# GpSimd takes two products of the compressed branch, and the first block's attention evicts before it looks for maxima

**Profiler page.** The page is one execution under the profiler, slowest core; times in us unless marked ns, Lnnn a source line. Parts: engine busy times, 40 slices in busy tenths (PEclk is TensorE's granted clock), DMA queues, the critical chain, the costliest instruction groups (busy, mean ns, idle before and its releaser), DMA issues.

```text
span 1890.5 us, 28094 instructions
## 1 busy us (share of the span) xinstructions
PE 1835.7 (97%) x10354; PEld 1463.3 (77%) x10354; DVE 1121.3 (59%) x1627; ACT 659.7 (35%) x1146; POOL 1530.4 (81%) x1093
## 2 busy tenths in 40 slices
PE   8998899999999999988999999999999999999997
PEld 6776678888888877766888888888877777778885
DVE  4778865574366456888546415767846667650342
ACT  4356652110011232767321001123556665640112
POOL 8993569988888898715998878988799998689994
PEclk9999999999999999999999999999999999999999
DMA  5251023443344223300234333532223333323231
GB/s 200 79 162 40 13 68 110 135 132 101 100 134 123 89 79 104 120 13 24 89 102 145 121 95 106 153 116 77 89 84 87 97 85 93 83 77 101 89 100 45
DMA packets 68690, 182.53 MB, mean 97 GB/s; under 512 B 23888, under 2 KB 24144, under 8 KB 68432
## 3 DMA queue, kind: packets, MB, share of 16 engines
q1 hardware_dynamic: 60480, 154.48, 26.3%
q10 hardware_dynamic: 8080, 26.32, 4.4%
HBM read 178.67 MB, written 2.10 MB: 96 GB/s over the span
## 4 chain that ended last, share of the span: by engine, by line
PE 78%; DVE 8%; POOL 6%; issue 4%; ACT 3%; DMA 0%; SPq 0%; POOLq 0%; DVEq 0%; ACTq 0%
PE PS L454 23%; PE PS L458 23%; PE PS L457 23%; POOL w_lo L2325 3%; DVE work L1887 2%; POOL w_hi L2320 2%; POOL w_hi L2318 1%; PE PS L997 1%; DVE PS L1842 1%; ACT work L1282 1%; PE PS L690 1%; PE PS L586 1%; PE PS L918 1%; PE PS L955 1%; ACT work L1304 1%
## 5 line engine op out<-in xcount | busy, mean ns | idle before, releaser
L2325 POOL TENSOR_TENSOR w_lo<-raw,w_hi 128x256 fp32r<-128x256 f32 (+2 forms) x606 | 786.3, 1297 | 64.9 <-ACT w_hi L1389 16.8
L454 PE MATMUL PS<-a_hi,w_hi 128*128 128x512 f32 x1168 | 462.8, 396 | 5.6 <-POOL w_lo L2325 5.0
L458 PE MATMUL PS<-a_hi,w_lo 128*128 128x512 f32 x1168 | 455.5, 390 | 0.0
L457 PE MATMUL PS<-a_lo,w_hi 128*128 128x512 f32 x1168 | 455.5, 390 | 0.0
L2318 POOL TENSOR_SCALAR w_hi<-raw 128x512 fp32r<-128x512 f32 x226 | 372.4, 1648 | 100.8 <-PE PS L454 84.7
L2320 POOL TENSOR_TENSOR w_hi<-raw,const 128x1024 fp32r<-128x1024 f32 (+1 forms) x192 | 339.6, 1769 | 100.9 <-PE PS L454 95.2
L454 PEld LDWEIGHTS PS<-a_hi,w_hi 128*128 128x128 f32 x1168 | 219.5, 188 | 62.2 <-issue 8.4
L458 PEld LDWEIGHTS PS<-a_hi,w_lo 128*128 128x128 f32 x1168 | 219.7, 188 | 46.7
L457 PEld LDWEIGHTS PS<-a_lo,w_hi 128*128 128x128 f32 x1168 | 219.8, 188 | 44.7 <-issue 0.7
L454 PE MATMUL PS<-b_hi,w_hi 128*128 128x512 f32 x552 | 222.1, 402 | 3.4 <-ACT zs L1462 2.9
L457 PE MATMUL PS<-b_lo,w_hi 128*128 128x512 f32 x552 | 215.2, 390 | 0.0
(11 more groups left out here) (343 smaller groups left out, 2687.4 us busy)
## 6 DMA issues: line engine op xcount, KB each, us to landing
raw<-weights SPq DMA_DIRECT2D x278, 512.0 KB, 3.5
work<-mod_w ACTq DMA_DIRECT2D x24, 512.0 KB, 3.5
work<-cmp_w ACTq DMA_DIRECT2D x4, 1024.0 KB, 7.2
proj<-cmp_w ACTq DMA_DIRECT2D x4, 1024.0 KB, 5.6
bias<-rpb SPq DMA_DIRECT2D x256, 12.0 KB
rgw<-rgw ACTq DMA_DIRECT2D x8, 256.0 KB, 2.7
out<-xc SPq DMA_DIRECT2D x8, 256.0 KB, 2.6
const<-const SPq DMA_DIRECT2D x1, 1436.5 KB, 15.1
```

Of the source, the lines that this page charges most:

```text
L454: ins = nc.tensor.matmul(out, wh, hi, start=start, stop=False)
L457: nc.tensor.matmul(out, wh, lo, start=False, stop=False)
L458: return nc.tensor.matmul(out, wl, hi, start=False, stop=stop)
L2325: ins = G.tensor_tensor(w_lo[:, r, k, :], raw[:, r, k, :], w_hi[:, r, k, :].bitcast(F32), ALU.subtract)
```

**Starting point.**

| what | us |
|---|---|
| median of 3 runs | 1894.14 (1894.01 to 1894.18) |
| the profiled execution's own time | 1893.17 |
| its span | 1890.5 |
| PE busy | 1835.7 (97%) |
| DVE busy | 1121.3 (59%) |
| ACT busy | 659.7 (35%) |
| POOL busy | 1530.4 (81%) |
| DVE busy in 160 to 180, 200 to 220, 220 to 240 | 17.14, 17.81, 18.04 of 20.00 each |
| POOL busy in the same stretches | 6.18, 10.11, 16.33 of 20.00 each |

**Computes.**

```python
s = jnp.einsum('bqghd,bcgd->bghqc', qb, kc)
p_cmp = masked_softmax(s, (cmp_end[None, :] <= t[:, None])[None, None, None])
o_cmp = jnp.einsum('bghqc,bcgd->bqghd', p_cmp.astype(vc.dtype), vc)
...
return gb[..., 0:1] * o_cmp + gb[..., 1:2] * o_slc + gb[..., 2:3] * o_win

def masked_softmax(s, mask):
    s = jnp.where(mask, s.astype(jnp.float32), -jnp.inf)
    m = jnp.max(s, axis=-1, keepdims=True)
    ...
    e = jnp.exp(s - m)
    d = jnp.sum(e, axis=-1, keepdims=True)
    return e / jnp.where(d > 0, d, 1.0)
```

**Change tried.**

- In pairs 1 to 3 DVE only finds the maximum over the compressed keys; GpSimd subtracts it, and ACT's exponential waits for GpSimd. DVE forms the sum and the factor, GpSimd scales. Pair 0 stays as it was.
- GpSimd's program takes these two operations of pair j after the split of output slot j-1: `compressed(1)` after slot 0, `compressed(2)` and then `gating_norm` after slot 1, `compressed(3)` after slot 2.
- In every step DVE does the eviction of a projection or of a gating bank before the two units' maxima instead of after them.

```diff
@@ TensorE, turn_compressed(j)
-                    pe.wait_ge(scaledc.sem, scaledc.seen_by("pe"))
+                    ready = scaledc_pool if j else scaledc
+                    pe.wait_ge(ready.sem, ready.seen_by("pe"))
@@ ScalarE, compressed_exps(j)
-                    act.wait_ge(maxc_ok.sem, maxc_ok.seen_by("act"))
+                    ready = maxc_gone if j else maxc_ok
+                    act.wait_ge(ready.sem, ready.seen_by("act"))
@@ VectorE, compressed_distances(j)
-                    V.tensor_reduce(maxc[:, :, :], pc, AX.X, ALU.max).then_inc(dve_chain.sem, 1)
+                    ins = V.tensor_reduce(maxc[:, :, :], pc, AX.X, ALU.max)
+                    if j:
+                        ins.then_inc(maxc_found.sem, 1)
+                        dve.wait_ge(maxc_found.sem, maxc_found.raised())
+                        return
+                    ins.then_inc(dve_chain.sem, 1)
                     dve.wait_ge(dve_chain.sem, dve_chain.raised())
                     TT(pc, pc, maxc[:, :, :].unsqueeze(3).to_broadcast([P, NT, 2, NC]), ALU.subtract)\
                         .then_inc(maxc_ok.sem, 1)
@@ VectorE, scale_compressed(j)
-                    TT(rc[:, :, :], rc[:, :, :], gN[:, :, both:both + BR + 1:BR], ALU.mult).then_inc(dve_chain.sem, 1)
+                    ins = TT(rc[:, :, :], rc[:, :, :], gN[:, :, both:both + BR + 1:BR], ALU.mult)
+                    if j:
+                        ins.then_inc(rc_ok.sem, 1)
+                        dve.wait_ge(rc_ok.sem, rc_ok.raised())
+                        return
+                    ins.then_inc(dve_chain.sem, 1)
                     dve.wait_ge(dve_chain.sem, dve_chain.raised())
                     TT(pc, pc, rc[:, :, :].unsqueeze(3).to_broadcast([P, NT, 2, NC]), ALU.mult).then_inc(scaledc.sem, 1)
@@ VectorE, the loop over the steps
                 for v in range(U // 2):
                     j, step = v // NT, v % NT
-                    for u in (2 * v + 2, 2 * v + 3):
-                        if u < U:
-                            maxima(u)
                     if v - 1 in HALVES and HALVES[v - 1][1] == 1:
                         evict_half(HALVES[v - 1][0])
                     if v - 1 in GATING_AT:
                         gated(GATING_AT.index(v - 1))
+                    for u in (2 * v + 2, 2 * v + 3):
+                        if u < U:
+                            maxima(u)
                     if 2 * v + 2 < U:
                         scale(2 * v + 2)
@@ GpSimd
+            def compressed(j):
+
+                pc = Pc[:, :, :, 0:NC]
+                pool.wait_ge(maxc_found.sem, maxc_found.seen_by("pool"))
+                G.tensor_tensor(pc, pc, maxc[:, :, :].unsqueeze(3).to_broadcast([P, NT, 2, NC]), ALU.subtract)\
+                    .then_inc(maxc_gone.sem, 1)
+                pool.wait_ge(maxc_gone.sem, maxc_gone.raised())
+                pool.wait_ge(rc_ok.sem, rc_ok.seen_by("pool"))
+                G.tensor_tensor(pc, pc, rc[:, :, :].unsqueeze(3).to_broadcast([P, NT, 2, NC]), ALU.mult)\
+                    .then_inc(scaledc_pool.sem, 1)
+                pool.wait_ge(scaledc_pool.sem, scaledc_pool.raised())
+
@@ GpSimd, the loop over the slots
                 split(n, *parts_of(n))
-                if PLAN[n][0] == "out" and PLAN[n][2] == 0:
-                    gating_norm(PLAN[n][1])
+                if PLAN[n][0] == "out" and PLAN[n][2] < HEADS // 2 - 1:
+                    compressed(PLAN[n][2] + 1)
+                    if PLAN[n][2] == 1:
+                        gating_norm(PLAN[n][1])
```

More of the change, by code:

```diff
@@ L373, in build @@
         gating_ok = Signal("gating_ok")
+        maxc_found = Signal("maxc_found")
+        maxc_gone = Signal("maxc_gone")
+        rc_ok = Signal("rc_ok")
+        scaledc_pool = Signal("scaledc_pool")
         su_ok = Signal("su_ok")
```

**Forecast.** The prediction took a tight DVE, ACT and TensorE loop as the bound, DVE busy nearly throughout. Holds of 9.1 and about 7.8 us, 17 together, less 1 us for evictions: 1894 + 16 = 1910 us, range 1903 to 1916.

**Effect.** The edit cost 1.4% of the run time.

The change made the kernel slower: 1920.92 us, median of 4 runs (1919.64 to 1924.29), against 1894.16 for the kernel before. The ratio is 1.0140 (95% interval 1.0128 to 1.0151), 26.8 us.

A forecast was written before the change was run, and what follows sets the result against it.

The forecast's parts named there:

- The direction and its cause: Attention loop: slower, chance 0.90, because GpSimd's order puts each subtraction behind a weight split and ScalarE's exponential waits.
- GpSimd's operations: Subtraction on GpSimd for pairs 1 to 3: about 0.7 us, from 0.81 for an operation of this size.
- How late the exponential is: ScalarE's exponential in the first layer: 3.8 us later for pair 1, 7.1 us later for pair 3.
- What of a hold stays on the loop: Attention loops, after slack and savings: 9.1 us lost in the first layer, about 7.8 in the second, 17 together.
- The evictions ahead of the maxima: Evictions first let TensorE turn the compressed part earlier, but DVE does the same work: 1 us back.
- VectorE's 5 us as a gain: Two operations of 0.42 us leave DVE for each of three pairs in two layers, about 5 us in all.
- the way to the other side: Other queues absorb ScalarE's later exponential; DVE's 5 us and some TensorE bank 7 waits gained: about 1887 us; faster, chance 0.05.
- Nothing gives time back behind the attention: Behind the attention TensorE is busy throughout, so nothing there can give time back.

**Why the prediction was right or wrong.**

The main cause of the 26.8 us is the place of GpSimd's subtraction behind a weight split in its own in-order program. ACT's exponential waits for it six times, 31.5 us in all instead of 6.7, and with ACT the whole loop of the attention. A kernel in which GpSimd did nothing but a multiplication of one column at that place, with the subtraction and the scaling left on VectorE, took 1921.7 us (26.3 above before); the changed kernel with these operations put ahead of the splits took 1896.2 (1.1 above).

- *The direction and its cause*: right. The prediction said that each subtraction would start only at the end of a split and made the exponential late by it; the trace shows the subtraction at 180.37 us, right at the split's end, in the first layer's pair 1.
- *GpSimd's operations*: put at about 0.7 us, measured 0.60. Right.
- *How late the exponential is*: right for pair 1, wrong for pair 3. For pair 1 the prediction had it 3.8 us later, counted from the split's start. Measured in the second layer: 7.11 us behind the start (834.45 less 827.34) instead of 3.64 (813.90 less 810.26), 3.5 us later. For pair 3 it had 7.1 us, the whole length of the split and the subtraction behind a normalisation that ends where it did. Counted from the first product of `gr1` (the projection that TensorE starts in step 10), the exponential came 8.21 us behind it in the first layer instead of 3.59, 4.6 later, and 7.47 instead of 3.80 in the second, 3.7 later. The hold of pair 2 had pushed the loop back by more than the normalisation, which now ended 1.45 us behind that product and not 3.99. The holds of pairs 2 and 3 overlap in this way; the prediction priced each as if it were alone.
- *What of a hold stays on the loop*: this is the step that failed. The prediction took slack and VectorE's savings off, without a row for the slack, and left 2.1 us for pair 1, 2.7 for pair 2, 4.3 and 3 for pair 3, 17 together. Measured: 3.2 and 5.0, 4.6 and 5.2, 5.1 and 3.1, together 26.3. Pairs 1 and 2 were taken at about half their size. Pair 3 came out near the forecast by luck, from a hold taken too long and a share of it taken too small. There is almost no slack: over the six pairs the exponentials come 23.8 us later and the loop loses 26.3. VectorE's next scaling was indeed only 2.1 us later at pair 1 of the second layer (10.35 us behind the first product of `su1`, the projection of step 2, instead of 8.26), but TensorE stood still too, for 3.48 us, and its values and half projection, which had run while VectorE worked, came behind the hold. The projection's second half there starts 11.79 us after the split's start, before it was 6.89: 3.5 us of that are the late exponential and 1.3 are values that take 2.83 us instead of 1.53.
- *The clock*: left out of the sum. Behind each of the six idle times TensorE worked for some microseconds at the lower level of its granted clock (0.50 at 836 to 840 us), and a product took 0.63 us instead of 0.39. With TensorE given repeated products during the holds the clock stayed at 1.00 in them and the kernel took 1913.5 us, 7.4 less than the change. At pair 1 of the second layer this divides the loss of 5.0 us: 3.2 stay with the clock at 1.00, against 2.1 forecast, and 1.9 are the clock. The 7.4 us are most of the distance between the forecast of 1910 us and 1920.9; the rest is slack that wasn't there and the 1 us that the evictions were to give back.
- *The evictions ahead of the maxima*: forecast as 1 us gained, wrong in sign. Alone they cost 5.6 us (1900.75). Behind the maxima they had used VectorE's waiting time for ACT; ahead of them they push the next exponentials back by their 0.69 us, and the wait of VectorE in step 4 went from 0.18 to 0.91 us. How much of the 5.6 us is this delay and how much a lower clock (a mean of 0.92 and 0.88 in the two attentions instead of 0.96) is open. On top of GpSimd's part they cost 1 to 2 us at most, which is within the noise (1920.9 against 1919.9).
- *VectorE's 5 us as a gain*: with GpSimd's operations ahead of the splits and the evictions as before the kernel took 1893.5 us, 1.9 less than the kernel before. So the way to the other side that the prediction named, with its gain of 7 us, isn't open even without holds.
- *Nothing gives time back behind the attention*: right. In the two profiled executions, whose spans differ by 32.0 us, the two attentions grew by 26.3, the stretch between them changed by 0.1 and the one behind them grew by 1.6.

**What to carry to other kernels.**

Work that is moved to an engine with spare time is priced by its place in that engine's program, not by its length: look at what the program does just ahead of it and when that ends (here 6 us of weight split ahead of 0.6 us of work). When a hold is counted, follow each engine of the loop through it and not only the busiest, and take slack off only where a row shows it (here 23.8 us of late exponentials became 26.3 us of loss). Holds by the same engine overlap: an earlier one can take away a part of the next. And where TensorE idles for some microseconds, price the work behind it at the lower clock as well. An instruction that frees a buffer early is worth nothing if it takes the place of time in which its engine would have waited anyway.

**What the runs showed of the hardware that was not expected.**

- Extra products made the kernel faster: with 28 more score products for TensorE (56 more matmul instructions in its profile) in two layers' holds the kernel took 7.4 us less, as the clock stayed up. The same values took 1.53 us at 1.00 and 2.83 at 0.50.
- Executions of one kernel differ with the clock: in those of the kernel before, 1892.3 us at a mean granted clock of 0.992 and 1898.2 at 0.987. The profiled execution of the changed kernel had 8 us at 0.50 (164 to 172 us) ahead of the first changed instruction that acts; its cause is open.
